# Inverses of the 32x32 diagonal blocks made during the projection, one block per partition

## What was changed

Levels 1 to 4 leave the prompt stage. Instead, during the projection, TensorE makes only the 32x32 diagonal blocks of all triangular matrices (8 tiles x 4 heads x 4 blocks = 128 blocks for each mixer), VectorE and ScalarE make the decays and masks for them, and the blocks go through DRAM so that each of the 128 partitions holds one whole block. There forward substitution inverts all 128 blocks at once in 30 dependent steps of two instructions: GpSimd does those of A, VectorE those of C. The inverses go to DRAM and come back by tile as the transposed blocks from which levels 5 and 6 start. For this, the projection blocks are reordered (`c2`, `c3`, `tails`, `c6`, `c7`, `c0`, the l blocks, `c1`, `c4`, `c5`, z), the gates move up behind q6 to q11, the norms are dealt out between the groups of the c and z blocks, and buffers are placed by hand.

```diff
+def near_step(eng, x, tmp, j):
+    n = 31 - j
+    t = tmp[:, 0:j * n].rearrange("p (c i) -> p c i", i=n)
+    eng.tensor_tensor(t, bc(x[:, 0:j, j], 2, n), bc(x[:, j, j + 1:32], 1, j), ALU.mult)
+    eng.drain()
+    eng.tensor_tensor(x[:, 0:j, j + 1:32], x[:, 0:j, j + 1:32], t, ALU.add)
+    eng.drain()
...
-        order = ["v0", "v1", "u0", "u1"] + [f"q{j}" for j in range(12)] + [f"c{j}" for j in range(8)] + ["z0"] \
-            + [f"l{j}" for j in range(6)] + ["tails", "z1", "z2", "z3"]
+        order = ["v0", "v1", "u0", "u1"] + [f"q{j}" for j in range(12)] + ["c2", "c3", "tails", "c6", "c7", "c0"] \
+            + [f"l{j}" for j in range(6)] + ["c1", "c4", "c5", "z0", "z1", "z2", "z3"]
...
 # SyncE, between the loads of projection weights
+                def to_instances(x, n, rows, inv):
+                    sp.wait_ge(s.near_rows, n)
+                    sp.dma_start(near[x], rows[:]).then_inc(s.near_out, 16)
+                    sp.wait_ge(s.near_out, NEAR_OUT["rows_" + x])
+                    for r in BLOCKS:
+                        sp.dma_start(inv[r], near[x][r].rearrange("j n i -> n j i")).then_inc(s.near_in, 16)
...
+                    if b == "c2":
+                        decays_in()
+                    if b == "c0":
+                        to_instances("A", 1, LcA, invA)
+                    if b == "z0":
+                        sp.wait_ge(s.invA, 1)
+                        sp.dma_start(near_inv["A"], invA[:]).then_inc(s.near_out, 16)
+                        sp.wait_ge(s.near_out, NEAR_OUT["inverse_A"])
+                        to_instances("C", 2, LcC, invC)
+                        prompt.sp_first(sp)
+                    if b == "z2":
+                        sp.wait_ge(s.invC, 1)
+                        sp.dma_start(near_inv["C"], invC[:]).then_inc(s.near_out, 16)
...
 # GpSimd, before its tiles
+                pool.wait_ge(s.near_in, 16 * 4)
+                for j in range(1, 31):
+                    near_step(pool, invA, tmpA, j)
+                pool.nop().then_inc(s.invA, 1)
...
 # TensorE, the blocks of A (those of C: the same count, from the decayed keys of C)
+                    for t in range(NT):
+                        for h in range(H):
+                            n = ((t % 4) * H + h) * 32
+                            for b, r in enumerate(BLOCKS):
+                                k = qkv[:, 4 + h, t * P + 32 * b:t * P + 32 * b + 32]
+                                last = pe.matmul(ps[r, 6 + t // 4, n:n + 32], k, k, start=True, stop=True)
...
 # VectorE, at the end of the projection
+                dve.wait_ge(s.near_in, 16 * 8)
+                dve.wait_ge(s.pj, at["l5"] + 1)
+                for j in range(1, 31):
+                    near_step(dve, invC, tmpC, j)
+                    if j == 18:
+                        normed(8)
+                dve.sem_inc(s.invC, 1)
+                prompt.dve_first(dve)
+                normed(9)
                 prompt.dve_tiles(dve)
...
 # TensorE, the preparation of a tile
-            for k in range(1, NLEV + 1):
-                w, done = NLEV * u + k, (NLEV - 1) * u + k - 1
...
-                (y_level(LTC, TC, 2, k) if k <= SMALL else y_join(LTC, TC, 2) if k < NLEV else y_top(LTC, TC, 3)).then_inc(s.YC, 1)
...
-                (t_level(TTA, yx[0][k - 1], 0, k) if k <= SMALL else t_join(TTA, yx[0][k - 1], 0) if k < NLEV else t_top(TA, TTA, 1)).then_inc(s.UA, 1)
+            pe.wait_ge(s.nT, 2 * nxt)
...
+            y_join(LTC, TC, 2).then_inc(s.YC, 1)
...
+            y_join(LTA, TA, 0).then_inc(s.YA, 1)
...
+            t_join(TTC, yx[1], 2).then_inc(s.UC, 1)
...
+            t_join(TTA, yx[0], 0).then_inc(s.UA, 1)
...
 # SyncE, for each tile
+            for x in "AC":
+                for b, r in enumerate(BLOCKS):
+                    sp.dma_start(TTs[x][e % 2][r, b % 2], near_inv[x][32 * b + 4 * e:32 * b + 4 * e + 4].rearrange("h c i -> c h i")).then_inc(
+                        (s.near0, s.near1)[e % 2], 16)
```

More of the change, by code:

```diff
@@ L214, in build, with place @@
[L214 to L224, removed]
+        def place(name, off, *shape):
+            with ExitStack() as area:
+                if off:
+                    area.enter_context(nc.sbuf_tensor("below_" + name, [P, off], F32))
+                return area.enter_context(nc.sbuf_tensor(name, list(shape), F32))
@@ new lines, in build @@
+        LATE = 14592
+        vbn = place("vbn", 0, P, 2, NTOK)
+        m.sguS = place("sgu_wT_sample", 2112, NS, H, NS)
+        sguT = place("sgu_wT", 2240, P, H, P)
+        sgb = place("sgu_bias", 2752, P, 2, P)
+        lnwb = place("sgu_ln", 3008, P, 2, DB)
+        lora, gup = place("lora_up", 3520, P, DC), place("g_up", 3776, P, DC)
+        hT = place("hT", 4032, P, KD, NEXT)
+        wbuf = [place(f"w_in_{u}", 12544 + 1024 * u, P, KD, P) for u in range(2)]
+        wg = place("w_gate_cols", LATE, P, KD, 32)
@@ new lines, in build @@
+        cst = place("conv_state_T", LATE + 256, P, 12, NB * 3)
+        tails = place("conv_tails", LATE + 544, P, 12, 3 + NB * 3)
+        shift1 = place("shift_1", LATE + 872, P, 1 + SEQ)
+        shiftS = [place(f"shift_sample_{u}", LATE + 1904 + 40 * u, P, NB * (1 + TB)) for u in range(2)]
+        gtk = place("gates_tokens", LATE + 1984, P, TILES, 2 * H)
+        gtmp = place("gates_tmp", LATE + 2056, P, 4, TILES, H)
+        gsel = place("g_by_sequence", LATE + 2200, NS, NB, H)
+        ssq = place("mix_ssq", LATE + 2232, P, TILES, 2)
@@ L230, in build @@
+        shift_order = [int(b[1:]) for b in order if b[0] == "c"]
+        norms = [4, 5, 6, 7, None, None, 0, 1, 2, 3]
         at = {b: n for n, b in enumerate(order)}
@@ L455, in _ @@
                         mix(j - 3)
[L456 to L483, removed]
+                    if j == 6:
+                        gate_columns()
+                    if j == 7:
+                        gate_transposes()
+                def before_c(b, c):
+                    for f in steps.get((b, c), ()):
+                        f()
@@ new lines, in block, with part, parts @@
+                def block(b):
+                    columns(b, lambda c: before_c(b, c))
+                def part(n, *cs):
+                    go = norm_chunk(n, m.ones if norms[n] is not None else m.blk64)
+                    def parts():
+                        if n == 0 and cs[0] == 0:
+                            pe.wait_ge(s.gate_act, GATE_ACT["decays"])
+                            pe.wait_ge(s.gate_act, GATE_ACT["rows"])
+                        if n == 4 and cs[0] == 0:
+                            pe.wait_ge(s.near_read, 1)
+                        if n == 7 and cs[0] == 0:
+                            pe.wait_ge(s.near_read, 2)
+                        for c in cs:
+                            go(c)
+                    return parts
@@ new lines, in near_grams_c, with go @@
+                def near_grams_c(e):
+                    def go():
+                        if e == 0:
+                            pe.wait_ge(s.nrm_ln, 3 * 7)
+                        pe.wait_ge(s.ekr, e + 1)
+                        for h in range(H):
+                            q, n = slice(64 * (h % 2), 64 * (h % 2) + 64), (2 * e + h // 2) * 32
+                            for r in BLOCKS:
+                                last = pe.matmul(ps[r, 6 + h % 2, n:n + 32], eac[e % 4][q, h // 2, r], eax[e % 4][q, h // 2, r], start=True, stop=True)
+                        last.then_inc(s.near_gram, 1)
+                    return go
@@ L484, in _ @@
+                block("c2")
+                block("c3")
+                pe.wait_ge(s.ev, at["tails"] - 1)
+                pe.wait_ge(s.tails, 1)
+                for b in range(12):
+                    last = pe.transpose(pbank("tails")[0:27, b // 4, (b % 4) * P:(b % 4) * P + P], tails[:, b, :], m.ident[:])
+                last.then_inc(s.pj, 1)
+                block("c6")
+                block("c7")
+                block("c0")
                 pe.wait_ge(s.drv, 1)
@@ L492, in _ @@
                     last.then_inc(s.pj, 1)
[L493 to L526, removed]
-                    if c == 2:
-                        pe.wait_ge(s.gcs, 1)
-                pe.wait_ge(s.ev, at["tails"] + 1)
-                columns("z1", between_z1)
-                columns("z2", between_z2)
-                pe.wait_ge(s.nrm_ln, 3 * 10)
+                for b in ("c1", "c4", "c5", "z0", "z1", "z2"):
+                    block(b)
+                pe.wait_ge(s.nrm_done, 10)
                 def columns_z3(c):
@@ L604, in norm, with square, norm_logs @@
+                def square(n):
+                    j = norms[n]
+                    if j is None:
+                        act.wait_ge(s.kr, n - 3)
+                    act.activation(sq, kk[n - 4] if j is None else qkv[:, j, :], ACT.Square).then_inc(s.sq, 1)
+                def norm_logs(n, *cs):
                     if n >= 1:
                         act.wait_ge(s.nrm_done, n)
-                    for c in range(3):
```

(168 more changed lines are left out.)

552 lines of the change are left out of this document (280 added, 272 removed).

## The program it belongs to

```python
proj = h @ p['w_in']
# A
diff = gc[..., :, None] - gc[..., None, :]
decay = jnp.where(causal, jnp.exp(jnp.where(causal, diff, 0.0)), 0.0)
lower = jnp.where(strict, jnp.einsum('bhnid,bhnjd->bhnij', k_beta, k) * decay, 0.0)
sol = lax.linalg.triangular_solve(eye + lower, rhs, left_side=True, lower=True,
                                  unit_diagonal=True)
# C
sk = jnp.einsum('bhvk,bhk->bhv', s, kk_t)
s = (s * w_t[:, :, None, :] - sk[..., None] * (kk_t * a_t)[:, :, None, :]
     + v_t[..., None] * k_t[:, :, None, :])
```

## Where the time went without the edit

| | |
|---|---|
| time, median of 3 runs | 1428.66 us (1424.12 to 1429.15) |
| the profiled execution: span from its first to its last instruction | 1427.0 us |
| busy share of that span: TensorE, VectorE, ScalarE, GpSimd | 94%, 33%, 24%, 35% |
| mean granted TensorE clock | 0.950 of full speed |
| first to last state product of the prompt stage (L1074) | 515.0 to 780.3 us |

### Its profile

The page is one execution under the profiler, slowest core; times in us unless marked ns, Lnnn a source line. Parts: engine busy times, 40 slices in busy tenths (PEclk is TensorE's granted clock), DMA queues, the critical chain, the costliest instruction groups (busy, mean ns, idle before and its releaser), DMA issues. The chain is left out here.

```text
span 1427.0 us, 34902 instructions
## 1 busy us (share of the span) xinstructions
PE 1335.3 (94%) x14613; PEld 946.4 (66%) x14613; DVE 470.2 (33%) x1180; ACT 347.5 (24%) x798; POOL 494.9 (35%) x754
## 2 busy tenths in 40 slices
PE   6999999999999999999999699997799999999990
PEld 5666666666665688888888445545577777777770
DVE  3025634322223254454545210215222222222223
ACT  4003111232254333333332122221111111111114
POOL 8000000000000445555554302010566666666662
PEclk9999999999999979999999899997999999999996
DMA  6111111111110000000000741126999989899837
GB/s 185 30 30 45 32 30 45 29 31 43 30 31 20 16 9 3 8 10 9 9 10 19 239 160 60 58 92 205 323 323 349 342 269 374 252 308 371 252 78 265
DMA packets 116437, 178.25 MB, mean 125 GB/s; under 512 B 15360, under 2 KB 63991, under 8 KB 116330
## 3 DMA queue, kind: packets, MB, share of 16 engines
q1 hardware_dynamic: 100200, 155.89, 31.7%
q0 software_dynamic: 15936, 20.57, 6.9%
q10 hardware_dynamic: 194, 0.23, 0.1%
HBM read 149.47 MB, written 27.19 MB: 124 GB/s over the span
## 5 line engine op out<-in xcount | busy, mean ns | idle before, releaser
L360 PE MATMUL ps<-hT,w_in 128*128 128x352 f32 (+1 forms) x1296 | 395.8, 464 | 0.8 <-DVE conv_state_T L720 0.8
L360 PEld LDWEIGHTS ps<-hT,w_in 128*128 128x128 f32 x1296 | 246.9, 191 | 140.2 <-issue 3.8
L2550 POOL DMA_INDIRECT sum_rows<-slot_out,scatter_rows x76 | 121.9, 1604 | 38.7 <-POOL scatter_rows L2549 26.1
L2589 PE MATMUL ps<-qkv,slot_T 128*32 128x256 f32 x1920 | 111.3, 383 | 9.0 <-DVE slot_T L2676 8.2
L2676 DVE TENSOR_TENSOR slot_T<-slot_raw_T,vecs 128x256 f32<-128x256 f32 x75 | 32.4, 432 | 214.5 <-PE ps L2589 214.5
L2589 PEld LDWEIGHTS ps<-qkv,slot_T 128*32 128x32 f32 x1920 | 75.5, 111 | 39.3 <-issue 10.6
L332 POOL DMA_DIRECT2D out_gdn_conv_prompt<-vbn x1 | 0.5, 518 | 288.1 <-ACT vbn L655 288.1
L2527 POOL DMA_INDIRECT gathered<-h_rows,gather_rows x79 | 83.1, 1052 | 20.5 <-issue 12.5
L2589 PE MATMUL ps<-cb,slot_T 128*32 128x256 f32 x1408 | 80.6, 379 | 0.0
L2633 ACT ACTIVATE slot_silu<-ps 128x128 f32<-128x128 f32 x77 | 21.5, 279 | 225.9 <-PE ps L2589 223.6
L2589 PEld LDWEIGHTS ps<-cb,slot_T 128*32 128x32 f32 x1408 | 55.4, 110 | 20.5
(11 more groups left out here) (632 smaller groups left out, 2255.0 us busy)
## 6 DMA issues: line engine op xcount, KB each, us to landing
w_in<-in_w_in SPq DMA_DIRECT2D x28, 512.0 KB, 3.9
qkv<-in_expert_w_gate SPq DMA_DIRECT2D x6, 2048.0 KB
qkv<-in_expert_w_up SPq DMA_DIRECT2D x6, 2048.0 KB
qkv<-in_expert_w_down SPq DMA_DIRECT2D x6, 2048.0 KB
cb<-in_expert_w_gate SPq DMA_DIRECT2D x5, 2048.0 KB
cb<-in_expert_w_up SPq DMA_DIRECT2D x5, 2048.0 KB
zg<-in_expert_w_down SPq DMA_DIRECT2D x5, 2048.0 KB, 22.0
third_w_down<-in_expert_w_down SPq DMA_DIRECT2D x5, 2048.0 KB
```

The source lines that it names most:

```text
L360: last = pe.matmul(pbank(b)[:, c, 0:n], w[:, k, :], hT[:, k, c * CH:c * CH + n], start=(k == 0), stop=(k == KD - 1))
L2550: pool.indirect_dma_start(quarter_sums, bass.IndirectOffsetOnAxis(ap=sidx[:, r:r + 1], axis=0), y[r][:], None, compute_op=ALU.add).then_in ...
L2589: last = pe.matmul(gu_bank[c4[c], 0:2 * QF].rearrange("p (x b d) -> p x b d", x=2, d=32), xT[:, k, :], of_quarter(by_block[u][k], c), star ...
```

## Measured

Faster: a run takes 6.0% less time than it did.

| | before | after |
|---|---|---|
| time, median of 4 runs | 1428.4 us (1424.12 to 1429.15) | 1341.33 us (1339.44 to 1343.27) |
| ratio, 95% interval | | 0.9399 [0.9381, 0.9417] |
| the profiled execution: own time, span | -, 1427.0 us | 1342.74, 1341.0 us |
| TensorE, VectorE, ScalarE, GpSimd busy | 94%, 33%, 24%, 35% | 92%, 35%, 27%, 39% |
| mean granted TensorE clock | 0.950 | 0.961 |

A forecast was written before the change was run, and what follows sets the result against it. TensorE was taken to bound the prompt stage. 93 us given back by the tiles, less 9 for diagonal-block matmuls and 14 for the chain and norms in the projection, made 70 us: 1360 us predicted, range 1332 to 1396 us.

The forecast's parts named there:

- the main mechanism: Prompt stage: TensorE hardly idles, so removing the matmuls of levels 1 to 4 shortens each tile; 93 us in all.
- The period of 26 us: Prompt stage: tiles would follow every 26 us instead of 37.6, giving back 11.6 us a tile, 93 us in all.
- the levels' matmuls as 13.4 us a tile: Prompt stage: removed matmuls of levels 1 to 4 take about 107 us for both mixers, 13.4 us of each tile.
- 2.3 us on what was left, for new waits: Prompt stage: joins alternating with VectorE copies and GpSimd's waits raise the remaining 23.7 us a tile to 26 us.
- The cost in the projection: Projection: 9 us of TensorE for small diagonal-block matmuls (7 to 10), plus 14 us for the chain and dealt-out norms.
- The chain of C in time for the first tile: Before first joins: if C's chain ends late, the first tile waits 110 us, about 1455 us; slower by over 0.5%: 0.08.
- Moving the gates: Gates moved within the projection: claimed to cost and gain nearly nothing.

## Review

### Why the prediction was right, and where its size was off

The forecast was 1360 us, the time is 1341.33 us. The direction and the main mechanism held; the size of the gain in a tile was the step that was off.

**The main cause.** The tiles of the prompt stage come every 23.4 us instead of 37.5, because TensorE, which is busy for over 96% of both, has less to do: the matmuls of levels 1 to 4, which in every tile doubled the inverted blocks from 2x2 up to 32x32, are gone. With only these matmuls put back, and nothing waiting for them, the period was 32.8 us: it grew by 9.45 us, TensorE's busy time by the same, and the other engines' work by nothing. With each round also put behind a copy on VectorE, and the fill work (means, norm sums, key transposes) between the levels as in the kernel before, the period was 37.2 us. So of the 14.1 us a tile, 9.45 are the matmuls, and 4.4 are the handshake between the rounds and the old order of the tile together, with some 6.5 us at half clock that they bring; 0.3 are left. Which of the two brings the half clock was not separated. In the kernel before with the levels alone left out and its tile in the new order, undisturbed tiles took 24.4 us.

**The period of 26 us, the step that failed.** The forecast took the levels' matmuls as 13.4 us a tile and put 2.3 us on what was left, for new waits. Both halves were wrong. The 13.4 us were three rows of busy time, doubled for the two mixers (107 us over eight tiles; the six rows themselves add up to 105.7). But the rounds of C and of A follow so closely that their rows overlap, and a sum of rows counts those stretches twice: together the six cover 11.0 us of a tile (the note ahead of the prediction, that a microsecond is counted for one group only, is mistaken). The matmuls by themselves took 9.45 us. And the waits did not grow: TensorE's idle time in a tile went from 1.4 to 0.8 us. The 4.4 us of handshake, order and half clock had no term in the sum at all. (The sum has a slip too: 37.6 less 13.4 is 24.2, not 23.7.) From the first Gram product of tile 1, with which its preparation starts, to the last tile's state product, the change gave back 109 us (11.6 + 97.6), where 93 were forecast; this 16 us is nearly the whole difference of the forecast 68 us (1428.4 - 1360) and the measured 87. That no other miss shows in the total is luck: the projection was forecast 6.3 us too dear, and 6.4 us were lost behind the last tile.

A row of matmuls that overlap is better priced by count and distance of starts, measured on the same shape. The Trainium skill's page "TensorE: Matmul & The Clock Gate", section "Wait — 56ns, not 53.3ns?", has a floor: start to start never drops below about 25 ns, however small the matmul. These traces go below it, and the measurement decides: the small matmuls put back alone went in pairs, to the lower and the upper half of the partitions, with starts 6 and 52 ns apart by turns, so that 320 instructions took 9.45 us, 29.5 ns each; the 512 instructions of the diagonal blocks took 5.6 us, 11 ns each.

**The cost in the projection.** The forecast was 23 us: 7 to 10 for the diagonal blocks' matmuls and 14 for waits. The traces show 16.7 us to the first Gram product: 5.6 us of those matmuls (forecast as 256 at 29 ns; in the trace they are 512 instructions at 11 ns, two errors that nearly cancel), three waits for norms of 2.0, 4.0 and 4.1 us, and time at half clock behind them, less what the old order had lost there itself. Without the substitution steps the first joins came 12.6 us earlier, 9 of it behind the first 300 us; 7 of these belong to the steps.

**The chain of C in time for the first tile.** It was the strongest way to the other side: if it ended late, the first tile would wait for 110 us. It ended in time: TensorE stood for 3.2 us before the first joins. VectorE's 60 instructions went from 442.7 to 468.6 us, and the first Gram product of tile 1 followed 22 us later.

**What had no term.** The loads of the sample stage are let go by GpSimd at the end of the next to last tile's output, which waits for TensorE's norm sum of that tile. The change puts this norm sum behind the joins, the loads start 6.5 us after the last tile's state product instead of 1.0 us before it, and 6.4 us of the gain are lost there. It is not the shortness of the tiles: with the small matmuls put back alone, and a period of 32.8 us, the loads were as late (6.5 us), after GpSimd had stood idle for 20.7 us; with the fill work and the handshake of the kernel before put back as well, they began 0.4 us ahead of the state product. No run moved the norm sum or the zeroing alone.

**Moving the gates.** Taken to cost and gain nearly nothing. In the kernel before with the levels alone left out, undisturbed tiles took 24.4 us against 23.4 with the whole change, so the reordered projection is not what shortens a tile; its price by itself was not measured.

### What to carry to other kernels

Where one engine is full in a stage, moving a serial chain of small pieces off it pays even if the new place does far more dependent work, as long as that place has an engine with room and is early enough; here 26 us of substitution on VectorE and 50 on GpSimd replaced 76 us of matmuls (8 x 9.45), and cost TensorE about 7 us. Price what is taken away by a filler of the same instructions without their waits, or by count and distance of starts, and not by adding the busy times of groups that overlap. And look for what an engine off the path lets go late in the stage, and follow back what it waits for: a piece of fill work that is moved to a later place in a tile can hold up the next stage.

### What the runs showed of the hardware

The half clock of the kernel before came once in every tile, 6.8 us at the 1.2 GHz level from the third tile on, though TensorE never stood for longer than 0.6 us in a tile. It did not come with the same number of small matmuls in one row (granted clock 1.00 from the second tile on), nor with full-size matmuls of about the same time (1.00), but it came back when each round had to wait for VectorE and the fill work stood between the rounds and no longer between the joins (0.91). Its price in matmuls of the same shape: the eight matmuls of the state product took 2.07 us at the half level and 1.13 us at the full one.

Once the clock was at the half level, the two rows of extra matmuls differed, in one profiled execution of each. After a stand of 3.2 us before the first tile it fell to half in both: with the full-size ones it was back at full after 3.4 us, with the small ones (64x64 by 32 columns) it stayed at half for 27.3 us, though TensorE hardly stood in that time.

The Trainium skill's page "TensorE: Matmul & The Clock Gate", section "A second HAM failure mode: psum-queue depth-cycling", tells of a bf16 kernel in which TensorE's frequent short idles between groups of matmuls let the clock swing between its two levels. The tiles with half clock here have such idles, of up to 0.4 us at the joins and tops. That they are the cause is not shown: one tile of the run with handshake and old order stood for 0.82 us in all, never over 0.26 us, and had 5.4 us at the half level, and the tiles with the small matmuls in one row stood for 0.80 us, up to 0.3 us at a time, and had none.
